# Decoder layer with 32 experts: filler rows dropped from gathers and scatters, second weight stored by row pairs, rounds of eight experts with 84 groups

### Which function is being tuned?

```python
D_MODEL = 1024; N_EXPERTS = 32; TOP_K = 4; D_FF = 1024
def moe_ffn(x, w_router, b_router, w1, b1, w2, b2):
    logits = (xf @ w_router + b_router).astype(F32)
    top_v, top_i = lax.top_k(logits, TOP_K)
    gates = jax.nn.softmax(top_v, axis=-1)
    ...
    def run_block(args):
        toks, gate, e = args
        xb = xf[jnp.minimum(toks, T - 1)]
        h = xb @ w1[e] + b1[e]                 # 1024 -> 2048
        x_glu = jnp.minimum(h[:, 0::2], SWIGLU_LIMIT)
        x_lin = jnp.clip(h[:, 1::2], -SWIGLU_LIMIT, SWIGLU_LIMIT)
        a = x_glu * jax.nn.sigmoid(SWIGLU_ALPHA * x_glu) * (x_lin + 1.0)
        y = a @ w2[e] + b2[e]                  # 1024 -> 1024
        return y.astype(F32) * gate[:, None]
    ys = lax.map(run_block, (row_tok.reshape(nb, blk), row_gate.reshape(nb, blk), blk_exp))
    out = jax.ops.segment_sum(ys.reshape(rows, D_MODEL), row_tok, num_segments=T + 1)[:T]
```

### What was edited?

1. Filler places get the block index 4 * NTOK, one past the last row of x1 and y, and the gather and the scatter are told to leave out rows beyond the bound. The spare rows behind y, and the store that set them, go.
2. A chunk of w2 (256 rows of 4 KB) goes to the partitions by pairs of adjacent rows (8 KB in one piece for each partition) instead of two rows that lie 128 apart. To match, the two transposes of the activations take every second column.
3. Rounds have eight experts with 4, 2, 3, 2, 3, 2, 3, 2 groups: 21 for eight experts, 84 in all. The four fullest experts hold 128 tokens, the next twelve 96, the other sixteen 64 (before: eight, eight and sixteen).
4. The constant for powers is set by a chained instruction, and the blank list by two memsets on VectorE in place of one memset and an iota.

```diff
-GROUPS = (4, 2, 3, 2)
+GROUPS = (4, 2, 3, 2, 3, 2, 3, 2)
 ROUND = len(GROUPS)
-FIRST = (0, 4, 6, 9)
+FIRST = tuple(sum(GROUPS[:a]) for a in range(ROUND))
...
-XBUF = ((0, 1, 2, 3), (4, 5), (0, 1, 2), (4, 5))
-XUSE = (2, 2, 2, 1, 2, 2)
-YUSE = (4, 4, 2, 1)
+XBUF = ((0, 1, 2, 3), (4, 5), (0, 1, 2), (4, 5), (0, 1, 2), (4, 5), (0, 1, 2), (4, 5))
+XUSE = (4, 4, 4, 1, 4, 4)
+YUSE = (8, 8, 4, 1)
...
-    y_dram = nc.dram_tensor("expert_rows", (NTOK + P, D), F32).ap()
+    y_dram = nc.dram_tensor("expert_rows", (NTOK, D), F32).ap()
...
                     sp.dma_start(rowpair(s), w2[0, bass.ds(e, 1), 2 * P * d:2 * P * d + 2 * P, :].rearrange(
-                        "e (k p) n -> p (e k) n", p=P)).then_inc(slot_in[s], 16)
+                        "e (p k) n -> p (e k) n", k=2)).then_inc(slot_in[s], 16)
...
-            pool.wait_ge(zeroed, 2)
-            link(nc.gpsimd.iota(blank[:, :, 1], [[0, LISTG // 4], [P, 4]], base=4 * NTOK, channel_multiplier=4,
-                                allow_small_or_imprecise_dtypes=True))
+            pool.wait_ge(zeroed, 3)
...
-                        ap=lists[a][:, g, 0:1].bitcast(U32), axis=0)).then_inc(xg_in[i], 16)
+                        ap=lists[a][:, g, 0:1].bitcast(U32), axis=0), bounds_check=4 * NTOK - 1, oob_is_err=False).then_inc(xg_in[i], 16)
...
-                    compute_op=ALU.add).then_inc(y_out[g], 16)
+                    compute_op=ALU.add, bounds_check=4 * NTOK - 1, oob_is_err=False).then_inc(y_out[g], 16)
...
-            act.dma_start(y_dram[NTOK:NTOK + P, :], X[:, 0, :]).then_inc(y_set, 16)
...
-                    ins = tr(bank(6 + g % 2)[:, P * u:P * u + P], lt[g % 2][:, P * u:P * u + P], ident)
+                    ins = tr(bank(6 + g % 2)[:, P * u:P * u + P], lt[g % 2][:, u::2], ident)
...
-            V.memset(blank, 0.0).then_inc(zeroed, 1)
+            V.memset(blank[:, :, 2:4], 0.0).then_inc(zeroed, 1)
+            V.memset(blank[:, :, 0:2], 4.0 * NTOK).then_inc(zeroed, 1)
...
-            order = tab[:, 0, 0:E].rearrange("p (i h o) -> p i h o", h=2, o=2)
+            order = tab[:, 0, 0:E].rearrange("p (i h o) -> p i h o", h=4, o=2)
...
-            link(V.tensor_scalar(capq, rank, 8.0, 32.0, ALU.is_lt, ALU.mult))
+            link(V.tensor_scalar(capq, rank, 4.0, 32.0, ALU.is_lt, ALU.mult))
```

More of the change, by code:

```diff
@@ L31 @@
 E, TOPK = 32, 4
-GROUPS = (4, 2, 3, 2)
+GROUPS = (4, 2, 3, 2, 3, 2, 3, 2)
 ROUND = len(GROUPS)
-FIRST = (0, 4, 6, 9)
+FIRST = tuple(sum(GROUPS[:a]) for a in range(ROUND))
 PER = sum(GROUPS)
-FIRST_PAIR = (0, 2, 3, 5)
-PAIRS = 6
+FIRST_PAIR = tuple(sum((n + 1) // 2 for n in GROUPS[:a]) for a in range(ROUND))
+PAIRS = sum((n + 1) // 2 for n in GROUPS)
 ROUNDS = E // ROUND
-XBUF = ((0, 1, 2, 3), (4, 5), (0, 1, 2), (4, 5))
-XUSE = (2, 2, 2, 1, 2, 2)
-YUSE = (4, 4, 2, 1)
+XBUF = ((0, 1, 2, 3), (4, 5), (0, 1, 2), (4, 5), (0, 1, 2), (4, 5), (0, 1, 2), (4, 5))
+XUSE = (4, 4, 4, 1, 4, 4)
+YUSE = (8, 8, 4, 1)
 AHEAD = E
-BANK0 = (0, 4, 0, 4)
+BANK0 = (0, 4) * 4
 TURN = 6
-EARLY = [1, 1, 1, 1]
+EARLY = [1] * ROUND
 OVER = 22
@@ L383, in decoder_layer @@
         cadd, prime = sml(2), sml(4 * PRIME, 1)
-        lists = [sml(2 * n).bitcast(I32).rearrange("p (g c) -> p g c", c=2) for n in GROUPS]
-        raw = [sml(4 * n).rearrange("p (g w) -> p g w", w=4) for n in GROUPS]
+        lists = [sml(2 * n).bitcast(I32).rearrange("p (g c) -> p g c", c=2) for n in GROUPS[0:4]]
+        raw = [sml(4 * n).rearrange("p (g w) -> p g w", w=4) for n in GROUPS[0:4]]
+        lists, raw = ([v[a % 4][:, 0:GROUPS[a], :] for a in range(ROUND)] for v in (lists, raw))
         cntf = sml(32)
@@ L442, in landed_w2 @@
         def landed_w2(j, a, c):
-            return j * 32 + (BEFORE[W2[a % 2][c]] + 16 * (a // 2 + 1))
+            return j * 8 * ROUND + (BEFORE[W2[a % 2][c]] + 16 * (a // 2 + 1))
         @block.sync
@@ L561, in _ @@
                 load_chunk(second, 8 + c, W2[1][c])
-            sp.wait_ge(y_set, 16 * (NT + 2))
+            sp.wait_ge(y_set, 16 * (NT + 1))
             for c in range(2, 4):
@@ L693, in _ @@
             dma(lnb, bass.AP(ln1_b.tensor, 0, [[0, P], [1, D]])).then_inc(ln_in, 16)
-            nc.gpsimd.memset(powc, -0.5).then_inc(pool_chain, 1)
-            link.count[pool_chain.name] += 1
+            link(nc.gpsimd.memset(powc, -0.5), wait=False)
             nc.gpsimd.iota(iota, [[1, E]], base=0, channel_multiplier=0, allow_small_or_imprecise_dtypes=True)
@@ L763, in _ @@
             gather(1, None, 1)
-            pool.wait_ge(y_set, 16 * (NT + 2))
+            pool.wait_ge(y_set, 16 * (NT + 1))
             def expert_rows(j, a):
@@ L1815, in _ @@
             ids = iota[0:1, 0:E]
-            order = tab[:, 0, 0:E].rearrange("p (i h o) -> p i h o", h=2, o=2)
+            order = tab[:, 0, 0:E].rearrange("p (i h o) -> p i h o", h=4, o=2)
             dve.wait_ge(order_mm, 2)
-            link(V.tensor_copy(order[:, :, :, 0], bank(3)[0:1, 0:16].rearrange("p (h i) -> p i h", h=2)))
-            link(V.tensor_copy(order[:, :, :, 1], bank(3)[0:1, 16:32].rearrange("p (i h) -> p i h", h=2)), order_ready)
+            link(V.tensor_copy(order[:, :, :, 0], bank(3)[0:1, 0:16].rearrange("p (h i) -> p i h", h=4)))
+            link(V.tensor_copy(order[:, :, :, 1], bank(3)[0:1, 16:32].rearrange("p (i h) -> p i h", h=4)), order_ready)
             link(V.tensor_copy(rank, bank(3)[0:1, E:2 * E]))
@@ L1890, in expert @@
                 if not (isinstance(n, int) and n + 2 >= E):
-                    read_list(ahead, a, j * 128 + 64 * (1 + (a + 2) // 2),
+                    read_list(ahead, a, j * 32 * ROUND + 64 * (1 + (a + 2) // 2),
                               [scattered_before(j, a - 1, g) for g in range(GROUPS[ahead])])
@@ L1895, in expert @@
                     activations(group, a, g)
-            link.loop([(dve_chain, 3 * PER), (idx_ready, 4), (b1_shuf, 4), (g_ready, PER), (a_ready, PER)])
+            link.loop([(dve_chain, 3 * PER), (idx_ready, ROUND), (b1_shuf, ROUND), (g_ready, PER), (a_ready, PER)])
             with dve.Fori(0, ROUNDS - 1) as j:
```

### Where does the old version spend its time?

How to read it: one execution, slowest core, us unless ns; L and a number is a source line. 1 busy time by engine, 2 the same in 40 slices (tenths; PEclk the granted TensorE clock), 3 DMA queues, 4 the chain that set the end, 5 groups by cost and what they waited for, 6 DMA issues and landing times.

```text
span 1617.5 us, 33932 instructions
## 1 busy us (share of the span) xinstructions
PE 1448.4 (90%) x13508; PEld 721.7 (45%) x13508; DVE 439.0 (27%) x1023; ACT 219.3 (14%) x524; POOL 340.1 (21%) x338
## 2 busy tenths in 40 slices
PE   7999997998869998999899899799989989989981
PEld 6778876774542433333243343233324334334330
DVE  2212534434553221212121122121212112212125
ACT  0003000333000111101111111110111111111010
POOL 5322201001231212121122122212112312221112
PEclk9999996558877999999999999999999999999995
DMA  9244002204036899999999999999999999999963
GB/s 304 44 88 113 27 27 89 79 1 173 14 131 253 312 405 394 409 394 402 406 393 392 405 391 405 395 390 395 402 404 382 394 403 391 406 397 401 403 233 114
DMA packets 127025, 467.50 MB, mean 289 GB/s; under 512 B 31382, under 2 KB 51962, under 8 KB 94096
## 3 DMA queue, kind: packets, MB, share of 16 engines
q1 hardware_dynamic: 98704, 425.45, 66.3%
q0 software_dynamic: 27440, 37.20, 10.0%
q10 hardware_dynamic: 736, 2.65, 0.4%
HBM read 442.74 MB, written 23.42 MB: 288 GB/s over the span
## 4 chain that ended last, share of the span: by engine, by line
PE 42%; DMA 12%; DVE 7%; SPq 5%; issue 3%; POOLq 0%; ACT 0%; POOL 0%; DVEq 0%
PE PS L1340 24%; PE PS L1362 15%; DMA ring<-in_w_moe_dram 12%; SPq L477 4%; DVE mix L1879 2%; DVE qmT L1884 1%; DVE qmT L1886 1%; PE PS L1353 1%; PE PS L1332 1%; DVE qmT L1883 1%; DVE qmT L1880 1%; SPq L473 1%; PE PS L1322 1%; DVE ring L1942 0%; DVE ring L1940 0%
## 5 line engine op out<-in xcount | busy, mean ns | idle before, releaser
L1340 PE MATMUL PS<-ring,mix 128*32 128x512 f32 x5632 | 635.3, 604 | 53.2 <-issue 31.0
L1340 PEld LDWEIGHTS PS<-ring,mix 128*32 128x32 f32 x5632 | 181.3, 111 | 466.6 <-issue 411.6
L757 POOL DMA_INDIRECT expert_rows<-mix,smalls x88 | 140.0, 1590 | 805.4 <-issue 496.8
L1879 DVE TENSOR_TENSOR mix<-PS,kn 128x512 f32<-128x512 f32 x88 | 60.9, 691 | 656.2 <-PE PS L1340 650.0
L1362 PE MATMUL PS<-ring,mix 128*32 128x256 f32 x3584 | 201.7, 380 | 0.0
L1362 PEld LDWEIGHTS PS<-ring,mix 128*32 128x32 f32 x3584 | 112.4, 110 | 76.8 <-issue 5.4
L748 POOL DMA_INDIRECT mix<-x_rows,smalls x88 | 87.4, 993 | 66.5 <-issue 57.7
L927 ACT COPY mix<-PS 128x512 f32<-128x512 f32 (+1 forms) x48 | 25.0, 553 | 528.2 <-PE PS L1332 528.2
L1025 PE MATMUL PS<-xT,ring 128*128 128x280 f32 x384 | 96.5, 414 | 0.0
L1013 PE MATMUL PS<-ring,xT 128*128 128x256 f32 (+1 forms) x400 | 94.5, 399 | 1.3 <-issue 1.1
L1025 PEld LDWEIGHTS PS<-xT,ring 128*128 128x128 f32 x384 | 75.5, 198 | 22.0 <-issue 1.9
(11 more groups left out here) (370 smaller groups left out, 1073.6 us busy)
## 6 DMA issues: line engine op xcount, KB each, us to landing
ring<-in_w_moe_dram SPq DMA_DIRECT2D x320, 1024.0 KB, 19.9
xT<-in_w_moe_dram SPq DMA_DIRECT2D x32, 1024.0 KB, 24.0
X<-in_w_moe_dram SPq DMA_DIRECT2D x32, 1024.0 KB, 24.5
ring<-in_w_in_dram SPq DMA_DIRECT2D x9, 1024.0 KB, 18.3
ring<-in_w_out_dram SPq DMA_DIRECT2D x4, 1024.0 KB, 10.4
expert_rows<-X ACTq DMA_DIRECT2D x5, 512.0 KB
X<-in_x_prompt_dram SPq DMA_DIRECT2D x4, 512.0 KB, 6.0
ring<-in_state_mlstm_C_dram POOLq DMA_DIRECT2D x1, 2048.0 KB, 16.2
```

What stands on the lines that cost most here:

```text
L757: nc.gpsimd.indirect_dma_start(out=y_blocks, out_offset=bass.IndirectOffsetOnAxis(ap=lists[a][:, g, 1:2].bitcast(U32), axis=0), in_=ysb[g] ...
L1340: ins = mm(bank(BANK0[a] + g)[32 * t:32 * t + 32, :], xgT[XBUF[a][g]][:, P * (k % 2) + 32 * (k // 2):P * (k % 2) + 32 * (k // 2) + 32], sl ...
L1879: link(V.tensor_tensor(ht, bank(BANK0[a] + g), b1b, ALU.add))
```

### How long did it take before?

| | |
|---|---|
| median time, 3 runs | 1615.84 us |
| profiled execution, time / span | 1619.37 / 1617.5 us |
| TensorE matmul busy | 1448.4 us, 90% of the span |
| GpSimd busy | 340.1 us, 21% |
| weight chunk, issue to landing, ring slots | 19.9 us median |
| queue of weight loads, share of 16 DMA engines | 66.3%, 425.45 MB |
| software queue (gathers, scatters), share | 10.0%, 37.20 MB |

### What was expected?

The prediction took DMA transfers to bound the expert part, with TensorE close behind. Fillers 26 us, row pairs 16 us and the spare-row store 1 us made 43 us off, giving 1573 us, 1548 to 1602 us in 8 of 10 cases.

### Did it help?

The kernel now needs 1.5% less time.

The kernel after takes 1590.19 us (median of 4 runs, 1588.0 to 1592.66) beside 1615.01 us for the kernel before: ratio 0.9852, 95% interval 0.982 to 0.9885. It is 25 us faster, where 43 us were forecast.

The account below looks back on a forecast made before the run.

Parts of the forecast that it names:

- The transfers set the pace, TensorE comes close behind: Expert part: four experts take 134 us, TensorE busy 124.9 us, DMA share 1.02 to 1.03; fewer groups mostly become TensorE idle time.
- Filler rows: Gathers and scatters: 26% of rows are filler, at 0.57 us per transfer; 3.3 us for four experts, 26 us over eight rounds.
- Row pairs: w2 loads: half as many packets save 0.45 us a chunk, 7.3 us for four experts; under a third taken, 16 us.
- the line through the averages of the two queues: Software queue packet 96 ns for 1.36 KB, weight queue 205 ns for 5.2 KB: 57 ns per packet whatever its size.
- the cautious third of the 57 ns line: w2 loads: under a third of the line's saving taken, 16 us, because rows added to DRAM make small packets dear.
- The parts simply add: Whole change: savings from fillers, row pairs and the spare-row store (1 us) were summed to 43 us.
- TensorE's floor: Expert part: TensorE is the floor, about 119 us busy for four experts with 10.5 groups.
- The strongest way to slower, an additional pass: If a fifth to eighth fullest expert exceeds 96 tokens, four extra groups follow, about 1650 us; slower overall had chance 0.10.

### Why was the prediction right in direction and 18 us too large?

The main cause of the measured gain: the transfers set the pace of the expert part, and the change takes 24 to 25 us of work off them. With TensorE's work cut in both kernels (three quarters of the second product left out) the change is worth the same, 1605.25 to 1580.55 us, as with full work, 1615.01 to 1590.19 us. By parts, with TensorE light: leaving out filler rows 15 us and row pairs for w2 6 us; the remaining 3 us are within the noise, and the rounds with 84 groups were not run alone in that form.

Step by step:

- **The transfers set the pace, TensorE comes close behind: right.** Cutting TensorE's busy time from 125 to 104 us for four experts, in the kernel before, took the time of four experts only from 135.0 to 134.3 us. The four groups left out became idle time for the most part, as forecast: in the kernel after, waits for weight chunks rose from 14.3 to 44.0 us of 800. Not wholly, though: the rounds of eight alone gave 10 us (5 to 11 by the interval), of which the transfers of four groups explain 3 to 5 us (an estimate: 1.05 MB at 400 GB/s, or 0.57 us for each of eight gathers and scatters). The rest is likely work and pauses of TensorE that are gone; it was not tried by itself.
- **Filler rows, forecast 26 us: too large.** Left out alone they gave 20 us (1616.22 to 1595.97 us), and 15 us with TensorE light, the store of the spare rows included. The number of filler rows was right: the software queue moved 6.0 MB less. The price was wrong. It was taken as the queue's recorded share of the engines, 9.4% of 800 us. That share is recorded packet durations, and the shares of all queues add up to 1.02 to 1.03, so some of these durations overlap on an engine. The recorded packet time of the kernel fell by 24 us (1249.2 to 1225.3 us over 16 engines) where the time fell by 15 to 20 us. The bytes came nearer: 6.0 MB of rows and 0.5 MB of spare-row store at 400 GB/s are 16 us. Which packets overlap was not shown; most of the recorded time that went was that of 1 KB rows added in DRAM, 103 ns each.
- **Row pairs, forecast 16 us: too large.** Alone they gave 11 us (1616.22 to 1605.05 us), with TensorE light 6 us. The step that failed is the line through the averages of the two queues, with 57 ns for a packet. What set the software queue's average apart were its 1 KB rows that are added in DRAM, 103 ns each, as the forecast suspected; its plain 4 KB packets took 161 ns in the expert part, those of the weight queue 165 ns. Within the weight queue, 166 ns for 4 KB and 318 ns for 8 KB leave 14 ns a packet; so even the cautious third of the 57 ns line, 16 us, was more than was measured. By the Trainium skill, "DMA: Bandwidth & Descriptors", section "Why small descriptors are slow (HBM only)", a packet on trn2 carries a fixed overhead of about three cycles; the records agree in that the fixed part is small beside 166 ns.
- **The parts simply add: wrong in the full kernel.** Alone the three gave 20, 11 and 10 us, together 25. With TensorE light, the first two gave 15 and 6 us beside 24 us for all. Two causes are shown. First, the four groups that the rounds of eight leave out hold 128 of the 736 filler places, so leaving out fillers has taken their rows already: 3 to 5 us by the estimate above stand in both sums. (The forecast counted them once.) Second, with fillers out and row pairs in, but 11 groups for four experts, the kernel took 1592.69 us, and TensorE's matmuls never waited for a weight chunk in the stretch of 20 experts; TensorE set their 133.1 us for four experts itself. Why the first two parts alone gave about 5 us more each at full work than with TensorE light is not settled; the intervals of the ratios, 0.2 to 0.3% to each side, are nearly as wide.
- **TensorE's floor, forecast about 119 us busy for four experts with 10.5 groups (125 us with 11): too low.** With 11 groups it was 133.1 us, of which 126.2 us were busy, 5.0 us a pause once a round, and 1.8 us waits for VectorE. The rounds of eight with 10.5 groups for four experts lower this floor: scaled from those numbers it is 120.5 + 2.5 + 1.8, about 125 us (an estimate), so the whole change is paced by transfers again, at 132.2 us. The step from the one to the other is within the noise, 1592.69 to 1590.19 us.
- **The strongest way to slower, an additional pass: did not happen.** The trace of the kernel after has 84 gathers and 84 scatters.

One theory held for one kernel only: that the DMA engines run short of free slots behind each expert with four groups, and that the gain goes there. With fillers out and row pairs in, but rounds of four, such a dip comes in every round (share 0.57 to 0.76 in windows of 4 us), and there TensorE is the limit. In the kernel after one dip was found (0.71 and 0.62 in two windows); with TensorE lighter it was gone, and the time of four experts hardly moved, 132.2 to 132.0 us.

### What carries over to other kernels?

Where the queues' shares add up to more than 1, price transfers that go away by their bytes at the rate of the stretch, and take the recorded packet time as the high estimate (here 16 us by bytes, 24 us by records, 15 to 20 us measured). Take a packet's fixed cost from two sizes of the same queue and the same kind of transfer, not from two queues. Before the gains of parts are summed, look whether two of them take away the same rows. And before savings on one engine are summed, write down the floor of the next one from its whole period, pauses included, since its busy time alone was 7 us of 133 too low here.

### What was not expected of the hardware?

- TensorE paused for about 5 us six times in the eight rounds of the kernel before, and twice in the four rounds of the kernel after, with nothing that the profile shows to wait for. The round is the body of a loop, and the last round stands behind the loop: seven passes have six returns, three passes two. So the pause belongs to the loop's return. In each of the eight pauses a packet of the instruction queue begins 0.5 to 2.3 us after TensorE stopped, so the code of the next pass is perhaps what it waits for; that was not tried by itself. The lines are from the wait views of TensorE, the kernel before from 500 to 1600 us, then the kernel after in its 20 experts:

```profile
PE PS L1340 <- issue: 31.0, 6, 6.2
```

```profile
PE PS L1337 <- DMA ring<-in_w_moe_dram: 38.7, 45, 3.0
PE PS L1350 <- DVE qmT L1884: 10.9, 14, 0.9
PE PS L1337 <- issue: 9.8, 2, 4.9
```

- A row left out of a gather or a scatter, its index out of bounds, still leaves something: the software queue has 26,672 packets instead of 27,440 though 2,944 rows of 1 KB are no longer added to y. In their place stand 2,432 packets of 8 bytes that take 9 ns each (the other 512 rows went with the four groups). Left-out rows are nearly free.
- The expert part ran at 398 to 405 GB/s in every kernel, with DMA shares of 1.01 to 1.03. The Trainium skill, "HBM Reference", section "Specifications (TRN2)", gives about 358 GB/s as a core's share when both cores of a pair stream, and about 425 GB/s for a core that streams alone. This kernel ran on one core, and the measured rate lies between the two, nearer to the second.
